# A decoder trunk with grouped experts: the ranked experts are taken in another order of pairs

## The edit

The list `wanted` is filled otherwise. Ranks are counted from 0, the largest. Before, pairs 2 to 7 held the ranks (0, 11), (1, 10), (2, 9), (3, 8), (4, 7), (5, 6). After, they hold (4, 7), (3, 8), (0, 11), (1, 10), (2, 9), (5, 6). The same ranks stay together and on the same side of a pair. It is filled by six iotas in place of two, and the waits for the constants count to 17 in place of 13.

```diff
--- before.py
+++ after.py
@@ -605,11 +605,11 @@
                    allow_small_or_imprecise_dtypes=True).then_inc(consts, 1)
             g.iota(numbers[:, :], pattern=[[1, NE]], base=0, channel_multiplier=0,
                    allow_small_or_imprecise_dtypes=True).then_inc(consts, 1)
-            for which, (step, base) in enumerate(((1, 0), (-1, RANKED - 1))):
-                g.iota(wanted[:, which:RANKED:2], pattern=[[step, RANKED // 2]], base=base, channel_multiplier=0,
+            for at, n, step, base in ((0, 2, -1, 4), (4, 3, 1, 0), (10, 1, 1, 5), (1, 2, 1, 7), (5, 3, -1, 11), (11, 1, 1, 6)):
+                g.iota(wanted[:, at:at + 2 * n - 1:2], pattern=[[step, n]], base=base, channel_multiplier=0,
                        allow_small_or_imprecise_dtypes=True).then_inc(consts, 1)
 
-            pool.wait_ge(consts, 13)
+            pool.wait_ge(consts, 17)
 
             def inv_std(norm, b):
 
@@ -938,7 +938,7 @@
 
             for gi, v_ in SC:
                 link(d.tensor_scalar(ada_cols(gi, v_), ada_cols(gi, v_), 1.0, None, ALU.add))
-            dve.wait_ge(consts, 13)
+            dve.wait_ge(consts, 17)
             d.tensor_reduce(strips[:, :], ident[:, 0:P:32], AX.X, ALU.add).then_inc(strips_r, 1)
             link(d.memset(fsum[:, :], 0.0))
             link(d.tensor_reduce(fold_strips[:, :].rearrange("p (h e) -> p h e", h=2),
@@ -1572,7 +1572,7 @@
 
             def first_modulation():
 
-                pe.wait_ge(consts, 13)
+                pe.wait_ge(consts, 17)
                 idle_work(3, 0)
                 pe.wait_ge(strips_r, 3)
                 pe.wait_ge(csil, 2)
```

## What the kernel has to compute

```python
def grouped_moe(h, router_w, router_b, w_gate, w_up, w_down):
    ...
    gates = jnp.sum(jax.nn.one_hot(expert_idx, N_EXPERTS, dtype=jnp.float32) * w[..., None], axis=1)
    gates = gates.astype(t.dtype)
    out = jnp.zeros_like(t)
    for e in range(N_EXPERTS):
        a = jax.nn.silu(t @ w_gate[e]) * (t @ w_up[e])
        out = out + gates[:, e:e + 1] * (a @ w_down[e])
    return out.reshape(B, S, D)
```

## The kernel as it stood

| | |
|---|---|
| median of three runs | 857.95 us (856.23 to 858.1) |
| profiled execution, its time | 857.49 us |
| its span | 855.8 us |
| granted TensorE clock, mean | 0.974 |
| busy: TensorE, VectorE, ScalarE, GpSimd | 91%, 44%, 15%, 9% |
| HBM read, mean rate over the span | 302.49 MB, 355 GB/s |
| chain that ended last | PE 73%, DMA 16%, DVE 6% |
| overflow rounds, start of their gate and up products | 273.47 us (layer 0), 681.39 and 715.05 us (layer 1) |
| TensorE's waits for transfers, 330 to 450 us (layer 0) | 10.5, 5.0, 4.2, 1.8 us |

### Its profile

One profiled execution on the slowest core, in us unless ns is written; L12 is line 12 of the kernel. 1 busy time (PEld: TensorE's weight loads), 2 busy tenths in 40 slices (PEclk: granted clock), 3 DMA queues, 4 the chain that ended last, 5 costly groups with the idle time before them and its releaser, 6 DMA issues.

```text
span 855.8 us, 11311 instructions
## 1 busy us (share of the span) xinstructions
PE 779.6 (91%) x3800; PEld 375.8 (44%) x3800; DVE 375.5 (44%) x964; ACT 130.5 (15%) x355; POOL 76.7 (9%) x149
## 2 busy tenths in 40 slices
PE   6899999999999899877949999999999988999784
PEld 3584576445333333322316747754533333333231
DVE  2185876546622222222135967755663213222205
ACT  1002143102200000000002103550320010000000
POOL 1000000011200000000004000121220010000000
PEclk9899999999999999988969999999999999999998
DMA  8999995195899899999999899722579988999991
GB/s 350 431 421 433 427 377 235 50 408 231 338 427 427 334 427 426 426 427 427 426 428 423 330 431 421 324 99 77 218 302 427 427 343 371 402 425 425 426 419 70
DMA packets 23412, 304.62 MB, mean 356 GB/s; under 512 B 2720, under 2 KB 3232, under 8 KB 5280
## 3 DMA queue, kind: packets, MB, share of 16 engines
q1 hardware_dynamic: 22752, 303.14, 84.9%
q10 hardware_dynamic: 576, 0.40, 0.1%
HBM read 302.49 MB, written 1.05 MB: 355 GB/s over the span
## 4 chain that ended last, share of the span: by engine, by line
PE 73%; DMA 16%; DVE 6%; ACT 2%; issue 1%; POOL 1%; DVEq 0%; POOLq 0%; ACTq 0%
PE ps L1844 12%; DMA ring<-in_moe_w_up_dram 9%; PE ps L1646 7%; PE ps L1675 7%; PE ps L1659 6%; PE ps L1852 6%; PE ps L1759 6%; PE ps L1866 5%; PE ps L1857 4%; DMA spare<-in_moe_w_up_dram 4%; DMA ring<-in_ada_w_dram 3%; PE ps L1550 2%; PE ps L1876 2%; PE ps L1827 2%; PE ps L1571 1%
## 5 line engine op out<-in xcount | busy, mean ns | idle before, releaser
L1844 PE MATMUL ps<-ring,hT 128*64 128x512 f32 x288 | 133.9, 620 | 13.9 <-DMA spare<-in_moe_w_up_dram 9.1
L1845 PE MATMUL ps<-ring,hT 128*64 128x512 f32 x224 | 101.8, 607 | 0.0
L1348 DVE TENSOR_TENSOR arena<-arena,ps 128x256 f32<-128x256 f32 (+1 forms) x32 | 11.9, 372 | 191.2 <-ACT arena L858 111.4
L432 DVE SCALAR_TENSOR_TENSOR spare<-ring,csig,spare 128x512 f32<-128x512 f32 x112 | 84.2, 752 | 3.8
L1844 PEld LDWEIGHTS ps<-ring,hT 128*64 128x64 f32 x288 | 39.9, 143 | 99.3 <-issue 99.3
L1857 PE MATMUL ps<-arena 128*128 128x512 f32 x144 | 66.5, 605 | 3.2 <-DVE arena L1357 3.2
L1646 PE MATMUL ps<-hT,ring 128*128 128x256 f32 x256 | 58.4, 392 | 1.5 <-ACT hT L730 1.5
L1852 PE MATMUL ps<-ring,arena 128*64 128x512 f32 x128 | 58.4, 598 | 0.2 <-DVE arena L1350 0.2
L1853 PE MATMUL ps<-ring,arena 128*64 128x512 f32 x128 | 58.4, 598 | 0.0
L1659 PE MATMUL ps<-ring,hT 128*128 128x512 f32 x128 | 55.9, 595 | 0.0
L1646 PEld LDWEIGHTS ps<-hT,ring 128*128 128x128 f32 x256 | 50.4, 198 | 8.9 <-ACT hT L730 1.6
(11 more groups left out here) (310 smaller groups left out, 1052.2 us busy)
## 6 DMA issues: line engine op xcount, KB each, us to landing
ring<-in_moe_w_gate_dram SPq DMA_DIRECT2D x26, 2048.0 KB, 17.1
ring<-in_moe_w_up_dram SPq DMA_DIRECT2D x26, 2048.0 KB, 15.8
ring<-in_ada_w_dram SPq DMA_DIRECT2D x24, 2048.0 KB, 14.6
ring<-in_moe_w_down_dram SPq DMA_DIRECT2D x24, 2048.0 KB, 13.4
ring<-in_fox_w_in_dram SPq DMA_DIRECT2D x6, 2048.0 KB, 20.3
spare<-in_moe_w_up_dram SPq DMA_DIRECT2D x6, 2048.0 KB, 16.0
stream<-in_moe_w_gate_dram SPq DMA_DIRECT2D x6, 2048.0 KB, 18.5
ring<-in_kv_ada_w_dram SPq DMA_DIRECT2D x4, 2048.0 KB, 14.5
```

What stands on the lines that cost most here:

```text
L432: ins = alu.scalar_tensor_tensor(out=dst, in0=w[:, k, :], scalar=csig[:, k:k + 1], in1=dst, op0=ALU.mult, op1=ALU.add)
L1844: t.matmul(ps[0:CAP, bank, :], lhs(k), wcols(ng)[:, k, :], start=(k == 0), stop=(k == KC - 1))
L1845: mm = t.matmul(ps[CAP:P, bank, :], lhs(k), wcols(nu)[:, k, :], start=(k == 0), stop=(k == KC - 1))
```

## Timing with the edit

Faster: a run takes 1.4% less time than it did.

The changed kernel takes 845.84 us (median; 842.93 to 848.12), the kernel before 857.8 us beside it: a ratio of 0.986, 95% interval 0.9845 to 0.9879, 12.0 us less. The profiled execution of the changed kernel, whose rows follow, is the quickest of its four: 842.93 us, span 841.2.

What follows compares the result with a forecast made beforehand. The prediction took weight transfers and TensorE to bound the expert stages, transfers going ahead only into slots TensorE has released. Its sum was 857.95 - 4.5 (layer 0) - 6.0 (layer 1) + 0.4 (start) = 847.9 us, range 844.5 to 852.5.

Steps and rivals of the forecast that it cites:

- Its mechanism: Expert stages: with the rounds two places later, TensorE releases slots some 11 us earlier and the weight transfers run unbroken.
- a new wait of 0.8 us in layer 1: Fourth or fifth pair: the earlier TensorE catches up with the landings and waits briefly, taking about 0.8 us off the gain.
- 0.4 us for the start: Ahead of TensorE's first matmul: four more small iotas cost about 0.5 us, partly hidden by weight loads; 0.4 us counted.
- Layer 0, forecast 4.5 us: Expert stage of layer 0: it ends waiting for transfers, so all 4.5 us lost by the stream should show as gain.
- Layer 1, forecast 6.0 us: Expert stage of layer 1: of 8.2 us lost, 6.8 us removable, less about 0.8 us for a new wait.
- the 6.8 us that TensorE waited for transfers: End of layer 1: waits of 4.2 and 2.6 us for weights, taken as all that can be removed with work unchanged.
- The way to the other side: Layer 1: TensorE waits some 10 us, then 22 us of rounds stall the ring; near 861 us; slower given 0.03.
- The two bounds: Expert stages: weight transfers, about 29.5 us a pair at 426 GB/s, and TensorE, less for a pair without a round.

## Looking back

### Why the prediction was right, and where its terms were off

The prediction was 847.9 us; the kernel took 845.84, from 857.8. Its mechanism held: the overflow rounds broke the weight stream where they stood, and two pairs later they do not. Two of its small terms were off: a new wait of 0.8 us in layer 1, which did not come, and 0.4 us for the start, which did not show.

- **The main cause.** The old order lost 12 us because the weight transfers ran out behind the overflow rounds. A round keeps TensorE for 11.1 us more before it releases the next slot of the ring of weights. In the old order the rounds came in the first ranked pairs, where TensorE was behind the landing weights: it had waited for none of them since the start of the stage. At the first round of layer 1, SyncE had 18.1 us of transfers under way when it fell silent for 18.9 us; they ran out (115 GB/s in the worst 5 us), and by the rates the stream lost 4.5 us in layer 0 and 8.2 us in layer 1. In the new order two ordinary pairs come first, 22.5 us of TensorE's time for each against 29.5 us of transfers (12 MB at 426 GB/s), so by this estimate TensorE makes up 2 x 7 = 14 us before the round comes. The trace bears it out: 33.5 us of transfers are then under way, 15.4 us more than before. SyncE is silent for just as long (20.5 us), but the transfers run on (419 to 441 GB/s in steps of 5 us). With no rounds at all (the tokens beyond an expert's slots are left out) and the old order the kernel took 844.92 us, with 382.69 us in the two expert stages; with no rounds and the new order the stages took 382.68 us, and with the rounds in the new order 382.59, against 394.36 before. So it is neither the order by itself nor the length of the rounds, but where the rounds stand in the stream.
- **Who waits.** SyncE waited 18.4 us for TensorE inside one such gap of the old order, while the transfers went on at 433 GB/s until what had been issued was through. The Trainium skill (DMA: Bandwidth & Descriptors, Anatomy of one DMA, in its part on GpSimd's path) says that DMA engines do not wait on semaphores and that the issuing sequencer does, before it dispatches; the trace agrees, for SyncE's queue.
- **Layer 0, forecast 4.5 us: right.** That its whole loss would show, since the stage ends waiting for weights, was measured as 4.65 us; it still ends in a wait for weights, 9.8 us (10.5 before).
- **Layer 1, forecast 6.0 us: too small.** The prediction took the 6.8 us that TensorE waited for transfers as the most that could be had there, and took 0.8 off for a new wait where TensorE would catch up with the landings. Layer 1 gave 7.1 us. The waits went from 6.8 us to none, and the new wait did not come in the profiled execution. That was in part luck. Each of the two profiles has one stretch in which matmuls began about 0.85 us apart in place of 0.43, the lower of the clock's two levels (1.2 and 2.4 GHz). Before, it came behind a wait of 4.2 us (granted 0.83 from 814 to 824 us) and cost 1.7 us; after, it fell in the first round (granted 0.66 from 725 to 730 us, after TensorE had been busy for 4.06 of the 5 us before; 12.48 against 11.13 us for a round) and cost 1.35 us. The difference of the two is the other 0.3 us. And after, the last awaited weights landed at 809.4 us (issued at 788.75, 20.6 us on the way) for products that began at 810.2, a margin of 0.8 us: an estimate from these times is that at the higher level throughout TensorE would have come 1.35 us earlier and waited for about 0.5 us.
- **The start, forecast 0.4 us slower: it was hidden.** The six iotas take 0.57 us in place of 0.25, and TensorE starts at 6.06 in place of 5.78 us, but its first large stage begins at 34.74 against 34.78 us; in the profile after, a weight transfer that landed at 29.40 us stands in the chain ahead of it. Two other profiles say the same: with six iotas and the old order TensorE started at 5.98 us and this stage at 35.57, with two iotas and no rounds at 5.65 and 35.60. With the six iotas and the old order the kernel took 858.11 us against 858.23.
- **The way to the other side** (TensorE runs out of weights first and pays for the rounds with no pairs left to catch up in, 861 us) exists, but not at this place. With the rounds in the last two pairs the kernel took 857.32 us, the whole gain gone, with an unbroken stream (425 GB/s) where it had broken and 10.4 us of waits for weights in layer 1. With the rounds one pair earlier than in the changed kernel it took 848.76 us, and one break of 1.3 us was left.
- **The two bounds nearly meet.** In layer 1 the stream alone needs 197.75 us: so long the stage takes in the old order without rounds, where TensorE waits 17.8 us for weights in all and the last awaited ones set the end. TensorE alone needed 197.80 us in the new order with its rounds, where it never waits for weights, and 196.45 us of that without the 1.35 us of the slower stretch. With the rounds one pair earlier the stage took 198.32 us with 1.8 us of such waits, which gives 196.5 us again. That the two kernels agree to 0.05 us is thus partly chance; but since the stream alone needs 197.75 us, little is left in that stage for another order of the same work.

### What to carry to other kernels

When a stage has a steady stream into a ring and a consumer with a few long items, this case says to put the long items neither first nor last: late enough that the items ahead have worked off the consumer's delay behind the stream, early enough that the ones behind can still absorb the new one. A silent issuing queue is no loss by itself: compare the gap with the time that the last piece issued ahead of it takes to land, and read the transfer rate in steps shorter than the gap. An estimate of what closing such a gap gives is the smaller of what the stream lost and what the consumer waits later on, taken stage by stage; here it gave 4.5 and 6.8 us, and 4.65 and 7.12 were measured.

### What was not expected of the hardware

The same projection at the start (128 matmul records of L1646), with the same work ahead of it, took different times in different executions; before and after the change:

```profile
34.78 30.63 PE ps L1646 x128
```

```profile
34.74 27.89 PE ps L1646 x128
```

The granted clock from 35 to 66 us was 0.91 in the first and 1.00 in the second; the other five profiles had 0.91 to 1.00 and 27.89 to 30.68 us, whatever the order or the iotas. One profile against one profile would have given 14.6 us between the spans, of which 2.7 are this; the expert stages, measured between fixed rows of the chain, gave 11.8.

For the rate of the stream, the Trainium skill (HBM Reference, Specifications) gives about 425 GB/s for a core that streams alone; the trace agrees, with 424 to 429 GB/s in the windows of 30 us and more in which the stream is whole.
